# Visiting the experts of the four groups in turn, and gathering token rows earlier

**Profile.** The page is one execution under the profiler, slowest core; times in us unless marked ns, Lnnn a source line. Parts: engine busy times, 40 slices in busy tenths (PEclk is TensorE's granted clock), DMA queues, the critical chain, the costliest instruction groups (busy, mean ns, idle before and its releaser), DMA issues. The chain is left out here.

```text
span 1271.7 us, 17296 instructions
## 1 busy us (share of the span) xinstructions
PE 1036.7 (82%) x5929; PEld 703.9 (55%) x5930; DVE 451.3 (35%) x916; ACT 292.4 (23%) x483; POOL 241.7 (19%) x435
## 2 busy tenths in 40 slices
PE   2889989886896798977899299999966899888970
PEld 1789867764454454544575177775544445444640
DVE  3742366525336222222211624431362222222114
ACT  3313346553100111111111632210001111111111
POOL 2120220302000233323222200000001323322222
PEclk9999989888898799999999699999977999999995
DMA  8022302341205499999985713326063999999925
GB/s 219 2 66 90 98 13 67 133 184 81 99 33 232 149 402 403 400 398 390 407 327 157 240 50 99 107 100 273 34 231 132 391 398 400 401 405 403 352 77 198
DMA packets 101389, 274.77 MB, mean 216 GB/s; under 512 B 18571, under 2 KB 57611, under 8 KB 84941
## 3 DMA queue, kind: packets, MB, share of 16 engines
q1 hardware_dynamic: 87804, 252.19, 52.7%
q0 software_dynamic: 9856, 16.94, 3.9%
q10 hardware_dynamic: 3664, 4.76, 1.1%
HBM read 263.75 MB, written 25.03 MB: 227 GB/s over the span
## 5 line engine op out<-in xcount | busy, mean ns | idle before, releaser
L686 PE MATMUL ps<-ring,work 128*64 128x256 f32 (+1 forms) x1984 | 257.7, 388 | 43.2 <-DMA ring<-in_moe_w_down 32.3
L686 PEld LDWEIGHTS ps<-ring,work 128*64 128x64 f32 (+1 forms) x1984 | 166.6, 145 | 117.8 <-issue 56.3
L813 PE MATMUL ps<-hT_r,ring_r 128*128 128x512 f32 x512 | 168.0, 405 | 4.3 <-DVE work_r L1348 2.4
L1486 DVE TENSOR_TENSOR work<-work,ps 128x256 f32<-128x256 f32 x64 | 27.0, 421 | 306.7 <-ACT work L1072 306.7
L703 PE MATMUL ps<-ring,work 128*64 128x512 f32 (+1 forms) x496 | 132.3, 606 | 0.7 <-issue 0.2
L813 PE MATMUL ps<-ring_r,hT_r 128*128 128x256 f32 x640 | 118.5, 287 | 3.9 <-DVE ring_r L1354 3.6
L813 PEld LDWEIGHTS ps<-hT_r,ring_r 128*128 128x128 f32 x512 | 99.1, 194 | 29.9 <-issue 4.8
L1077 ACT ACTIVATE work<-ps 128x1024 f32<-128x1024 f32 x64 | 65.6, 1024 | 197.6 <-PE ps L703 194.8
L1950 POOL DMA_INDIRECT pair_rows<-work,half_now x57 | 58.1, 1020 | 251.2 <-issue 251.2
L813 PEld LDWEIGHTS ps<-ring_r,hT_r 128*128 128x128 f32 x640 | 100.9, 194 | 4.5 <-issue 4.3
L672 PE MATMUL ps<-ident,work 128*128 128x128 f32 x512 | 75.7, 293 | 32.4 <-DMA work<-xn_rows,tok_now 26.3
(11 more groups left out here) (250 smaller groups left out, 1179.3 us busy)
## 6 DMA issues: line engine op xcount, KB each, us to landing
ring<-in_moe_w_gate SPq DMA_DIRECT2D x62, 1024.0 KB, 13.3
ring<-in_moe_w_up SPq DMA_DIRECT2D x62, 1024.0 KB, 15.7
ring<-in_moe_w_down SPq DMA_DIRECT2D x62, 1024.0 KB, 15.3
ring<-in_ab_w_in SPq DMA_DIRECT2D x14, 1024.0 KB, 7.9
ring<-in_c_w_in SPq DMA_DIRECT2D x24, 512.0 KB, 6.3
work<-pair_rows SPq DMA_DIRECT2D x8, 1024.0 KB, 8.0
x_sb<-in_x SPq DMA_DIRECT2D x8, 512.0 KB, 5.0
ring<-in_ab_w_out SPq DMA_DIRECT2D x2, 2048.0 KB, 10.1
```

The lines of the kernel that those rows point to most:

```text
L686: mm = pe.matmul(o.rearrange("s (g f) -> s g f", g=2), xt[:, k, 0:SMALL if small else CAP], rhs, start=(k == 0), stop=(k == KT - 1))
L813: mm = pe.matmul(out, a, b, start=(k == 0 and n == 0), stop=(k == KT - 1 and n == 2))
L1486: dve.tensor_tensor(hid_v.rearrange("p (f c) -> p f c", f=FT), sil_v.rearrange("p (f c) -> p f c", f=FT), ps[:, bank, :].rearrange("p (f g ...
```

**Old kernel.**

- median of 3 runs: 1276.69 us (1274.01 to 1277.22)
- the profiled execution: 1273.53 us, span 1271.7 us
- TensorE busy: 1036.7 us, 82%
- Pool busy: 241.7 us, 19%
- DMA: 274.77 MB, mean 216 GB/s
- granted TensorE clock, mean: 0.931
- expert stage of layer 0: first scatter at 440.4 us, the last but one at 696.7 us
- expert stage of layer 1: first scatter at 983.3 us, last at 1235.5 us

**Task.**

```python
N_GROUPS = 4
EXPERTS_PER_GROUP = 8
EXPERT_FF = 256
...
    'moe_b_rg': 19.573,
...
    g_val, g_idx = lax.top_k(g_prob, 1)
    ...
    e_val, e_idx = lax.top_k(e_sel, 2)
    ...
    for g in range(N_GROUPS):
        hg = jax.nn.silu(jnp.einsum('td,edf->tef', xt, w_gate[g])) * jnp.einsum('td,edf->tef', xt, w_up[g])
        y = y + jnp.einsum('tef,efd->td', hg * gates[:, g, :, None], w_down[g])
```

**Patch.** Round i of the loop now visits expert i of each of the four groups, in place of four neighbours in one group. The weight loads, the token counts, the gathers and the scatters all use that number. The buffers and waits go by the position in the order, as before. Pool now issues the gather of position p + 5 ahead of the scatter of position p, where it issued that of p + 4 behind it; the gather waits until the rows of position p + 1 have been transposed out of its buffer.

```diff
@@ -50,6 +50,7 @@
 RING = 4
 SLOT = 3 * KT * FF
 XB = 4
+AHEAD = 1
 LAM_INIT = 0.2
 NEG = -3.0e38
 MASK = -1.0e30
@@ -412,6 +413,10 @@
                 body(i, False, False)
             body(NE // RING - 1, False, True)

+        def expert_at(i, b):
+
+            return i + b * EG
+
         def weights_of(layer, u):

             n = 2048 if layer == 0 else 3072
@@ -463,7 +468,7 @@

             def load_expert(layer, i, b, down_free=None):
                 s = (EXPERT_USE[layer] + b) % RING
-                load_matrices(layer, i * RING + b, ring[:, s, :], slot_loaded[s], down_free)
+                load_matrices(layer, expert_at(i, b), ring[:, s, :], slot_loaded[s], down_free)

             def load_last_expert(layer):

@@ -717,7 +722,7 @@
                     transpose_rows(xg[:, b, :], gT_done)

                 def tokens_of(i, b):
-                    return pe.value_load(cnt_i[0:1, layer, bass.ds(i * RING + b, 1)], min_val=0, max_val=S)
+                    return pe.value_load(cnt_i[0:1, layer, bass.ds(expert_at(i, b), 1)], min_val=0, max_val=S)

                 def sized(count, step):

@@ -1963,10 +1968,11 @@
                 for b in range(2):
                     pool.wait_ge(xn_stored[b], 32 * (layer + 1))

-                def gather_step(e, b):
-
+                def gather_step(i, b):
+
+                    e = expert_at(i, b)
                     pool.tensor_copy(tok_now[:, b:b + 1], slot_tok[:, layer, bass.ds(e, 1)]).then_inc(tok_copied, 1)
-                    pool.wait_ge(tok_copied, base + e + 1)
+                    pool.wait_ge(tok_copied, base + i * RING + b + 1)
                     pool.sem_inc(indirect_turn, 1)
                     count = tokens_of(layer, e)
                     with pool.If(count > SMALL):
@@ -1978,26 +1984,42 @@
                             gather(layer, tok_now[0:TINY, b:b + 1], xg[0:TINY, b, :], xg_loaded[b])

                 for b in range(XB):
-                    gather_step(b, b)
+                    gather_step(0, b)
                 pool.wait_ge(halves_ready, layer + 1)

-                def body(i, first, last):
+                def gather_ahead(i, b):
+
+                    pool.wait_ge(gT_done, base + i * RING + b - XB + 1)
+                    gather_step(i, b)
+
+                for b in range(AHEAD):
+                    gather_ahead(1, b)
+
+                def scatter_step(i, b):
+                    e = expert_at(i, b)
+                    g = base + i * RING + b
+                    pool.tensor_copy(half_now[:, b:b + 1], slot_half[:, layer, bass.ds(e, 1)])
+                    pool.tensor_copy(pair_now[:, b:b + 1], slot_pair[:, layer, bass.ds(e, 1)]).then_inc(
+                        pair_copied, 1)
+                    pool.wait_ge(y_ready, g + 1)
+                    pool.wait_ge(pair_copied, g + 1)
+                    pool.sem_inc(indirect_turn, 1)
+                    with pool.If(tokens_of(layer, e) > SMALL):
+                        scatter(layer, pair_now[:, b:b + 1], y_sb[:, b % 2, :], y_stored[b % 2])
+                    with pool.Else():
+                        scatter_halves(layer, half_now[:, b:b + 1], y_sb[:, b % 2, 0:512], y_stored[b % 2])
+
+                def body(i, rounds_left):
                     for b in range(RING):
-                        e = i * RING + b
-                        pool.tensor_copy(half_now[:, b:b + 1], slot_half[:, layer, bass.ds(e, 1)])
-                        pool.tensor_copy(pair_now[:, b:b + 1], slot_pair[:, layer, bass.ds(e, 1)]).then_inc(
-                            pair_copied, 1)
-                        pool.wait_ge(y_ready, base + e + 1)
-                        pool.wait_ge(pair_copied, base + e + 1)
-                        pool.sem_inc(indirect_turn, 1)
-                        with pool.If(tokens_of(layer, e) > SMALL):
-                            scatter(layer, pair_now[:, b:b + 1], y_sb[:, b % 2, :], y_stored[b % 2])
-                        with pool.Else():
-                            scatter_halves(layer, half_now[:, b:b + 1], y_sb[:, b % 2, 0:512], y_stored[b % 2])
-                        if not last:
-                            pool.wait_ge(gT_done, base + e + 1)
-                            gather_step(e + XB, b)
-                expert_loop(pool, body)
+                        more, slot = divmod(b + AHEAD, RING)
+                        if more < rounds_left:
+                            gather_ahead(i + 1 + more, slot)
+                        scatter_step(i, b)
+
+                with pool.Fori(0, NE // RING - 2) as i:
+                    body(i, 2)
+                body(NE // RING - 2, 1)
+                body(NE // RING - 1, 0)
                 for b in range(2):
                     pool.wait_ge(y_stored[b], 16 * (NE // 2) * (layer + 1))

```

**Outcome.** The edit saved 0.68% of the run time.

The changed kernel takes 1267.33 us (median of 4 runs, 1265.94 to 1269.53), the kernel before 1276.8 us. The ratio is 0.9932, with a 95% interval of 0.9912 to 0.9952: faster by 9.5 us, where 24 us were forecast.

A forecast was written before the change was run, and what follows sets the result against it. Transfers were taken to bound the small experts and TensorE the large ones standing together at layer 0's end. Savings of 17 + 5 + 2, or 24 us, from 1276.7 gave 1252 us, range 1240 to 1267.

The forecast's parts named there:

- the 17 us for layer 0: Layer 0's end: with only small experts behind the last load, the last scatter comes at about 685 us, 17 us saved.
- the 5 us for layer 1: Layer 1, two large experts: transfers were saturated nearly to the last load, so only the tail shrinks, by about 5 us.
- the 2 us for the earlier gather: Both layers: it removes 26.3 us of transposes waiting for rows, mostly where transfers are saturated, so only 2 us count.
- Step 1: Expert stages: transfers bound small experts, 6.9 us of TensorE in 8.0 us of transfers; TensorE bounds large ones, 11.39 us each.
- Step 2: Layer 0: five large experts spread over positions 7 to 23, transfers continuing under them, small ones last; 17 us saved.
- Step 3: Layer 1: only the tail behind the last load shrinks, by about 5 us, with only two large experts there.

**Why the prediction was wrong.**

The direction was right, and so was the mechanism named: large experts, each 11.4 us of TensorE's time, were moved under weight loads that limit the small ones. The size was not: 24 us forecast (which from 1276.7 us gives 1252.7, not 1252), 9.5 us measured (1276.8 to 1267.33 us). The terms that failed are the 17 us for layer 0 and the 5 us for layer 1, and the 2 us for the earlier gather misjudged what the order needs.

**The main cause of the gain, and why it needs both parts.** With small experts the weight transfers set the pace. Spreading the large ones is worth something only if transfers go on without a gap while TensorE works on them. The new order with the old place of the gather took 0.51% more than the kernel before (1281.18 us beside 1275.51): TensorE waited 23 us for token rows in layer 0, again and again just ahead of a large expert, and the transfers fell to 376 GB/s in a stretch in which the changed kernel moved 403. The earlier gather with the old order took 0.29% more (1279.73 us). Both together take 0.68% less. With half the weight bytes, where transfers limit nothing, both parts together shortened layer 0's stage by only 1.2 us (255.0 to 253.8 us), against 6.2 us with all bytes. The prediction gave the gather 2 us, as a small extra; the two kernels that differ in the gather alone, 1.0051 and 0.9932 of the kernel before, put it at 1.2% in the new order, some 15 us. This error doesn't show in the sum, since both parts were in the change.

**Step 1, what bounds the stages: right.** With half the weight bytes and the same TensorE work, layer 0's stage fell from 284.4 to 255.0 us in the old order, and TensorE was busy 99.71 of 100 us.

**Step 2, 17 us in layer 0: the failed term of the sum; 6.2 us in the profiles.** The prediction put the last scatter at about 685 us; it came at 695.6. It had rightly seen that the last load would be issued at nearly the same time (657.36 us, before 657.48), that only small experts (two) stand behind it, and that only the work behind it could shrink. But 685 us leaves 27.5 us behind the issue, and it took 38.2. The prediction doesn't say how the 27.5 us are made up; the 13.9 us in which this load landed in the kernel before and two small experts of 6.9 us would nearly give them (27.7 us). In the changed kernel the same load took 18.6 us to land, with the transfers still saturated (DMA share 0.97 from 662 to 664 us, where it had been 0.42). TensorE began the first of the two experts 1.3 us later, needed 6.8 us for it, and from the start of the very last one to the last scatter 11.5 us went by, not 6.9. Before, the load landed early but TensorE came to that expert 9.1 us after it, and 43.1 us passed from the issue to the last scatter. So 4.9 us were saved behind the last load, and counted from the stage's first gather that load was issued 1.3 us earlier: 6.2 us.

The order of the large experts does matter, and not only what stands last: with them first and small ones last the kernel took 1274.83 us, 0.14% under the kernel before, against 0.68% for the spread order. I had computed 1283 to 1292 us for it, so the price of large experts in front was set too high too.

**Step 3, 5 us in layer 1: wrong; the stage took 279.5 us, before 278.4.** The prediction took 5 us off the work behind the last load. That work, from the issue of the load to the last scatter, fell only from 38.1 to 37.0 us, and counted from the first gather the load itself was issued 2.2 us later. The transfers could end no earlier: from 245 to 250 us behind the first gather the DMA share was 0.77 before and 0.87 after. And there were only two large experts to move, some 9 us of extra TensorE work (2 x (11.4 - 6.8)).

**What the prediction left out, the clock.** It counted every product at the full clock. In the changed kernel the waits for weights are longer (39.5 us in 18 waits, before 32.3 us in 19), and the products behind them often ran at the lower of the two levels: 6.43 us in place of 3.67 after a wait of 3.31 us, with a granted clock of 0.50 from 660 to 665 us. Over the kernel the same 1984 gate and up matmuls took 270.3 us in place of 257.7. The Trainium skill, in "TensorE: Matmul & The Clock Gate", section "HAM oscillation — how this bites in real kernels", describes waits for transfers between bursts of matmuls that make the next burst start at half rate; the trace agrees. With matmuls put into that wait, the same products took 3.67 us. What the 12.6 us cost in total was not shown. Behind the last wait of each layer the lower clock took 2.8 and 1.7 us. In layer 0 most of the 2.8 us were not on the path: with the wait filled, TensorE came to the last load's weights 0.96 us before they had landed, and the work behind them began only 0.7 us earlier.

**Rows and weights share the engines.** The transposes' waits for rows fell from 26.3 us to the 6.3 us of one stage's first gather, nearly as forecast. At the same time the waits for weights grew by 7.2 us (32.3 to 39.5) and the products by the 12.6 us above. The Trainium skill says, in "DMA: Bandwidth & Descriptors", section "Issuing engines are not separate DMA queues", that transfers started by any engine run on the same 16 DMA engines and interleave. This case agrees: in the new order with the old place of the gather, a gather of 128 rows was issued at 541.18 us and held TensorE until 549.84 us, in a stretch in which the DMA engines were busy throughout (share 1.02, 417 GB/s) with weights and rows together.

**Open.** The stages of the profiled executions account for 4.0 of the 9.5 us; where the rest of the median difference lies was not shown. Why the earlier gather alone costs 3.9 us in layer 0 is read from one place of one trace, a wait of 3.50 us and products of 6.56 us ahead of the large experts; no run took the clock out of it.

**What to carry to other kernels.**

To spread heavy pieces over a stage that transfers limit, first look at what else the heavy piece waits for: here its token rows, which came too late by 3.5 us and turned the gain of 0.7% into a loss of 0.5%. The gain is bounded by what is left behind the last load. Take its landing time from a stretch in which the transfers are saturated (18.6 us here, where the unsaturated end of the kernel before had 13.9), and count the last piece up to its last store (11.5 us, where TensorE's share of a piece was 6.8). And ask whether the transfers had been running dry at all before; in layer 1 they hadn't, and nothing was won.

**What the runs showed that I had not expected.**

- Two changes that each slow the kernel (1.0051 and 1.0029) make it faster together (0.9932).
- Three short waits were cheaper than one long one: 0.86, 0.77 and 1.31 us left the products at 3.67 us, and one wait of 3.50 us was followed by 6.56 us for them. The length alone doesn't tell: one wait of 3.44 us in the kernel before was followed by 3.67 us, and waits of 1.81 to 1.85 us in the kernel with the earlier gather alone by products of 5.36 us.
- The last weight load of layer 0 took 18.6 us to land in the changed kernel, although the mean DMA share in the last 9 us of these (667 to 676 us) was only 0.30.
- A float32 matmul of 128x512 showed as two instructions of 0.45 us each, so five of them took 4.46 us.
